# Router on unnormalised rows, membership permuted by products, planning of extra rounds moved among the experts

## The chip, the cores and the metric

The kernel runs on one core of one Trainium2 chip. The metric is device microseconds of one execution. The engines named below are TensorE (PE; PEld is its weight load), VectorE (DVE), ScalarE (ACT), GpSimd (POOL) and SyncE (SP). SP issues the ordinary DMAs, POOL the indirect ones.

## The reference, cut to what matters

One layer: a mixer (convolution beside sparse attention), then a mixture of 32 experts over 1024 tokens of width 1024, four experts per token.

```python
h = h + jnp.concatenate([u, a], axis=-1) @ w_out[l]
xn = rmsnorm(h, norm_ffn_g[l])              # h * rsqrt(mean(h*h) + eps) * gain
logits = xn @ w_router + b_router           # (1024, 32)
top_vals, top_idx = lax.top_k(logits, 4)
gates = jax.nn.softmax(top_vals, axis=-1)
# for each expert e, on the rows xb of its tokens:
gu = xb @ w_gate_up[e] + b_gate_up[e]       # (rows, 2048)
g, u = jnp.split(gu, 2, axis=-1)
g, u = jnp.minimum(g, 7.0), jnp.clip(u, -7.0, 7.0)
y = (g * jax.nn.sigmoid(1.702 * g) * (u + 1)) @ w_down[e] + b_down[e]
h = h + gate * y                            # at the expert's tokens
out = rmsnorm(h, norm_final_g)
```

## The kernel before

All engines are programmed by hand: each has its own instruction list, runs it strictly in order, and waits on semaphores that another engine (or a DMA) raises. The first 780 us compute the mixer and are the same in both kernels. The part that is changed begins with the output projection.

**Tile loop.** The 1024 tokens are 8 tiles of 128 rows. For tile t, PE (`moe_tensor`, L764) multiplies the mixed rows by `w_out`: 16 matrix products of 512 columns, in two parts of 8, the attention half of the inner dimension first and the convolution half second. DVE adds the residual x (L956) and signals `s_h2`. ACT (`root`, L644 and L646) squares the row and takes a root. DVE refines the reciprocal and writes `hn2`, the normalised row with the gain (L968). PE turns `hn2` in eight 128x128 transposes (`turn_hn2`, L740) into two PSUM banks, ACT copies them to SBUF (L656), and PE makes the router's logits of 32 columns (`router`, L749). PE's list at step t is: projection of tile t, `turn_hn2(t - 1)`, `router(t - 2)`. ACT's list at step t is `root(t)`, then the copy of tile t - 1. DVE's `route` (L937 to L945) takes the four largest logits and writes `member`, a 0/1 table of token by expert.

**Parameters.** SP loads the router's weights, constants, biases and two gains (L522 to L525) when the convolution branch is ready, then x again, tile by tile (L527, L538), through one queue in that order.

**Order of the experts.** After the last tile PE counts the tokens per expert (L777), DVE sorts the 32 counts (L978 to L984) into `perm`, PE turns all expert biases into that order (L784, L786), DVE rewrites the tokens' choices as places in the order and builds a permuted `member` (L992 to L997), and PE sums ranks (L795). From the ranks DVE makes `picks` (L931); PE sums a slot list (L802) and spreads it (L808); DVE turns it into row indices (L906 to L909); POOL gathers the rows; DVE transposes them (L1041), and the first expert begins.

**Experts.** `items` are the 32 experts by descending place, with fixed widths of 128 to 192 rows. For item n PE makes 8 gate/up steps j (L834, 32 instructions each), and after them the down product (L842). DVE's `swiglu` (L1068 to L1076) follows each step. After step 2 PE builds the slot list of item n + 1 (L802) from `picks`, which DVE makes after `swiglu` of step 0 (L931). After the down product DVE turns the result back (L1052) and adds it to the gathered rows of h (`add_rows`, L1059). POOL writes these back.

**Extra rounds.** If an expert has more tokens than its width, extra rounds follow. `plan_extras` (L1080 to L1106, DVE, after the last item) works out how many, and raises `s_plan`. Every engine then goes through a loop of 31 rounds that does work only where the number of rounds says so. At the end SP reads h back, ACT and DVE normalise it (L720, L723, L1157 to L1162), and SP stores the output.

## Time and profile before

| | us |
|---|---|
| median of three timed runs | 2569.33 (2567.96 to 2569.72) |
| the profiled execution, its own time | 2568.33 |
| its span, first to last instruction | 2566.5 |
| PE busy in the span | 2400.4 (94%) |
| DVE busy | 1338.3 (52%) |
| ACT busy | 418.6 (16%) |

The span is the time between the first and the last instruction in the trace of one execution; that execution took 1.8 us more than its span. Busy times overlap between engines and can't be added. PE is the engine that is almost always at work.

### The profile page before, as it was taken

To read this page: it belongs to the slowest core of one execution; us is meant where nothing else is said; L and a number is where in the kernel's file an instruction comes from. 1 tells how busy PE (TensorE), PEld (TensorE's weight loads), DVE (VectorE), ACT (ScalarE), POOL (GpSimd) and SP (SyncE) were. 2 spreads that over 40 slices of the span, in tenths; PEclk is the share of its full clock that TensorE was granted. 3 is DMA by queue.
4 is the path that set the end of the run, shared out by engine and by line. 5 is a ranking of instruction groups with operands and counts; after the bars stand their busy time and mean duration, and the time that the engine had idled before them with its cause. 6 is when DMAs were issued, how large, how long until landed. Compare 5 with 4: busy or idle time off the path is not lost.

```text
span 2566.5 us, 38230 instructions
## 1 busy us (share of the span) xinstructions
PE 2400.4 (94%) x15454; PEld 1974.5 (77%) x15454; DVE 1338.3 (52%) x2903; ACT 418.6 (16%) x931; POOL 560.9 (22%) x541
## 2 busy tenths in 40 slices
PE   7899999598999959999999999999999999999990
PEld 5444444244544559999999999999999999999990
DVE  5489999898964353344333333333333333343325
ACT  5250111102331111111111111111111111111111
POOL 0000325300000012233232232232232242232310
PEclk9899999799999969999999999999999999999995
DMA  6000100001004269989899898888888788787823
GB/s 172 34 33 0 66 1 1 5 1 66 1 0 127 82 218 338 330 313 322 307 315 319 298 313 299 299 307 293 287 311 296 268 310 287 277 307 241 298 87 140
DMA packets 226471, 511.26 MB, mean 199 GB/s; under 512 B 33296, under 2 KB 33680, under 8 KB 226256
## 3 DMA queue, kind: packets, MB, share of 16 engines
q1 hardware_dynamic: 204544, 449.31, 50.6%
q0 software_dynamic: 21744, 59.40, 6.4%
q8 instruction: 127, 2.08, 0.3%
q14 instruction: 56, 0.46, 0.1%
HBM read 474.72 MB, written 33.95 MB: 198 GB/s over the span
## 4 chain that ended last, share of the span: by engine, by line
PE 74%; DVE 22%; issue 2%; ACT 1%; DMA 1%; DVEq 0%; SPq 0%; ACTq 0%
PE ps L834 40%; PE ps L842 20%; DVE arena L1705 7%; DVE arena L1733 6%; PE ps L764 3%; PE ps L1394 3%; PE ps L1430 3%; DVE arena L1802 2%; PE ps L1478 1%; DVE arena L1765 1%; PE ps L802 1%; PE ps L749 1%; PE ps L1524 1%; DMA arena<-in_x 1%; DVE arena L1162 0%
## 5 line engine op out<-in xcount | busy, mean ns | idle before, releaser
L834 PE MATMUL ps<-arena 128*128 128x128 f32 (+8 forms) x8192 | 1031.0, 287 | 7.5 <-issue 7.5
L834 PEld LDWEIGHTS ps<-arena 128*128 128x128 f32 x8192 | 1014.5, 191 | 12.4 <-issue 7.5
L842 PE MATMUL ps<-arena 128*128 128x128 f32 (+8 forms) x4096 | 508.9, 286 | 0.0
L842 PEld LDWEIGHTS ps<-arena 128*128 128x128 f32 x4096 | 505.9, 191 | 0.0
L1068 DVE TENSOR_SCALAR arena<-ps,arena 128x128 f32<-128x128 f32 (+8 forms) x256 | 93.8, 366 | 574.1 <-PE ps L834 574.1
L611 POOL DMA_INDIRECT h_scratch<-arena x151 | 162.1, 1074 | 850.9 <-DVE arena L1059 814.7
L593 POOL DMA_INDIRECT arena<-xn_scratch,arena x151 | 144.2, 955 | 541.2 <-DVE arena L909 466.5
L682 ACT ACTIVATE arena<-arena 128x128 f32<-128x128 f32 (+8 forms) x256 | 82.6, 322 | 963.6 <-DVE arena L1068 959.6
L1394 PE MATMUL ps<-arena 128*128 128x512 f32 (+1 forms) x640 | 237.6, 529 | 1.2 <-ACT arena L1307 1.2
L1052 DVE STREAM_TRANSPOSE arena<-arena 128x320 f32<-128x320 f32 (+2 forms) x128 | 62.4, 489 | 333.1 <-ACT arena L691 332.6
L1394 PEld LDWEIGHTS ps<-arena 128*128 128x128 f32 x640 | 109.9, 190 | 114.4 <-issue 112.4
L603 POOL DMA_INDIRECT arena<-h_scratch,arena x151 | 145.3, 962 | 196.5 <-DMA h_scratch<-arena 159.9
L1705 DVE TENSOR_SCALAR_CACHE_REDUCE arena<-arena 128x384 bf16<-128x384 f32 (+2 forms) x192 | 168.9, 942 | 1.1
L1733 DVE SCALAR_TENSOR_TENSOR arena<-arena 128x1024 f32<-128x1024 f32 x120 | 166.2, 1385 | 3.1
L691 ACT ACTIVATE arena<-ps,arena 128x128 f32<-128x128 f32 (+8 forms) x256 | 93.9, 380 | 398.8 <-PE ps L842 397.4
L764 PE MATMUL ps<-arena 128*128 128x512 f32 x256 | 111.7, 594 | 2.1 <-DVE arena L1821 2.1
L1446 PE MATMUL ps<-arena 128*128 128x512 f32 x256 | 110.1, 592 | 1.2 <-ACT arena L1297 1.2
L1446 PEld LDWEIGHTS ps<-arena 128*128 128x128 f32 x256 | 48.6, 190 | 62.8 <-issue 62.8
L764 PEld LDWEIGHTS ps<-arena 128*128 128x128 f32 x256 | 48.0, 190 | 60.3 <-issue 57.4
L1074 DVE TENSOR_TENSOR arena<-arena 128x128 f32<-128x128 f32 (+8 forms) x256 | 78.9, 308 | 29.3
L1041 DVE STREAM_TRANSPOSE arena<-arena 128x256 f32<-128x256 f32 x151 | 82.7, 608 | 19.1 <-DMA arena<-xn_scratch,arena 18.8
L1070 DVE TENSOR_SCALAR arena<-ps,arena 128x128 f32<-128x128 f32 (+8 forms) x256 | 91.4, 357 | 0.0
(269 smaller groups left out, 1787.3 us busy)
## 6 DMA issues: line engine op xcount, KB each, us to landing
arena<-in_w_gate_up SPq DMA_DIRECT2D x128, 2048.0 KB, 14.6
arena<-in_w_down SPq DMA_DIRECT2D x32, 4096.0 KB, 15.7
arena<-in_w_in SPq DMA_DIRECT2D x6, 2048.0 KB, 8.1
arena<-in_x SPq DMA_DIRECT2D x16, 512.0 KB, 6.3
xn_scratch<-arena SPq DMA_DIRECT2D x9, 512.0 KB, 2.6
h_scratch<-arena SPq DMA_DIRECT2D x9, 512.0 KB, 3.6
arena<-in_w_out SPq DMA_DIRECT2D x1, 4096.0 KB, 14.2
arena<-h_scratch SPq DMA_DIRECT2D x8, 512.0 KB, 6.7
```

The lines of the kernel that those rows point to most:

```text
L593: nc.gpsimd.indirect_dma_start(xg[:, i, :], None, x_quarters, bass.IndirectOffsetOnAxis(slot_idx[it.slot][:, i:i + 1], 0)).then_inc(s_gat, 16)
L603: nc.gpsimd.indirect_dma_start(h_rows[:, i, :], None, h_quarters, bass.IndirectOffsetOnAxis(slot_idx[it.slot][:, i:i + 1], 0)).then_inc(s_ ...
L611: nc.gpsimd.indirect_dma_start(h_quarters, bass.IndirectOffsetOnAxis(slot_idx[it.slot][:, i:i + 1], 0), h_rows[:, i, :], None).then_inc(s_ ...
L691: nc.scalar.activation(yT[:, f % 4, 0:it.width], ps[:, 3 + f % 4, 0:it.width], ACT.Identity, bias=biasdT[:, f, place]).then_inc(s_yT, 1)
L764: last = nc.tensor.matmul(wo_banks(t)[:, n, :], mix(k, t), wout[:, k, 512 * n:512 * n + 512], start=(k == CC), stop=(k == CC - 1))
L834: last = nc.tensor.matmul(ps[:, j % 3, a * CAP:a * CAP + w], w_gu[j // 4][:, k, a, c:c + P], xgT[:, k, 0:w], start=(k == 0), stop=(k == KD ...
L842: return nc.tensor.matmul(ps[:, 3 + f % 4, 0:w], w_dn[it.down][:, k, P * f:P * f + P], hT[:, k, 0:w], start=(k == 0), stop=(k == FJ - 1))
L1068: V.tensor_scalar(gmin[:, 0:w], ps[:, j % 3, 0:w], biasT[:, j, place], LIMIT, ALU.add, ALU.min).then_inc(s_glm, 1)
L1394: last = nc.tensor.matmul(ps[:, u % 2, 0:n], hnT[:, k, t * P:t * P + P], w[:, k, 0:n], start=(k == 0), stop=(k == KD - 1))
L1446: last = nc.tensor.matmul(ps[:, bank, :], w[:, k, m * P:m * P + P], hnT[:, k, 512 * n:512 * n + 512], start=(k == 0), stop=(k == KD - 1))
L1705: V.tensor_scalar((ranks.bitcast(BF16), selg)[t % 2][:, 0:w], score[:, t, 0:w], bits[:, t:t + 1], None, op, ALU.add, accum_out=count[:, t: ...
L1733: ins = V.scalar_tensor_tensor(dst, src[:, k:k + SEQ], w[:, k:k + 1], dst, ALU.mult, ALU.add)
```

## The change

PE turns `h` itself rather than `hn2`, so the transposes wait for the residual sum and not for the norm. The gain is multiplied into the router's weights once (`w_rt`, with `gain_cols`), and the row's norm is applied to the logits in `route`. The router's weights and the gain are loaded in 16 pieces that match the order of columns in h. PE's list puts `turn_h(t - 1)` between the two halves of the projection of tile t, and `router(t - 1)` right behind it. The permuted `member` is made by PE (transposes of `member`, then products with `permb`) instead of by DVE, the ranks are summed ahead of the biases, and DVE's work on the tokens' places moves behind the first slot list. The first expert's first half of the gate/up weights comes in two parts. The gates of the first slot list are summed between the first expert's steps. `put_h` waits group by group. The planning of extra rounds is cut in two and put behind the items 1 and 2.

```diff
+        N_PAR, N_BIAS = 22, 2
...
+        def list_step(it):
+            return 4 if isinstance(it.n, int) and it.n == 0 else 2
...
+        def load_first(sp, e):
+            for q in range(2):
+                for a in range(2):
+                    sp.dma_start(w_gu[0][:, :, a, 256 * q:256 * q + 256], wgu_src[e, :, :, a, 256 * q:256 * q + 256]
+                                 ).then_inc(s_w0[q], 16)
...
                 sp.wait_ge(s_uo, 2 * CC)
-                for dst, src in ((w_rt, w_router[0].rearrange("(k p) e -> p k e", p=P)),
-                                 (ramps, consts[:, K_IOTA:K_IOTA + CAP + 3 * NE]),
+                for f in range(4):
+                    for h in range(2):
+                        sp.dma_start(w_rt[32 * f:32 * f + 32].rearrange("p (g h) e -> p g h e", h=2)[:, :, h, :],
+                                     w_router[0].rearrange("(h f g c) e -> f h c g e", h=2, f=4, g=4)[f, h]).then_inc(s_par, 16)
+                        sp.dma_start(gain_cols[32 * f:32 * f + 32].rearrange("p (g h) -> p g h", h=2)[:, :, h],
+                                     norm_ffn_g[0].rearrange("(h f g c) -> f h c g", h=2, f=4, g=4)[f, h]).then_inc(s_par, 16)
+                for dst, src in ((ramps, consts[:, K_IOTA:K_IOTA + CAP + 3 * NE]),
...
-                load_half(sp, e, 0)
                 if n == 0:
+                    load_first(sp, e)
                     sp.wait_ge(s_bT, 1)
                 else:
+                    load_half(sp, e, 0)
                     sp.wait_ge(s_gu, FJ * n)
                 load_half(sp, e, 1)
...
             def put_h(it):
-                pool.wait_ge(s_add, it.groups_before + it.groups)
-                carry(it)
                 for i in range(it.groups):
+                    pool.wait_ge(s_add, it.groups_before + (i + 1))
+                    carry(it)
                     nc.gpsimd.indirect_dma_start(h_quarters, bass.IndirectOffsetOnAxis(slot_idx[it.slot][:, i:i + 1], 0),
                                                  h_rows[:, i, :], None).then_inc(s_put, 16)
...
+            act.wait_ge(s_mtp, 1)
+            nc.scalar.activation(memberT, ps[0:NE, 6, :].bitcast(BF16), ACT.Copy).then_inc(s_mT, 1)
...
+                    if isinstance(it.n, int) and it.n == 0 and j == 1:
+                        act.wait_ge(s_listg, 1)
+                        copy_list(it, 3)
+                    if later and j == list_step(it) + 1:
...
-            def turn_hn2(t):
-                pe.wait_ge(s_hn2, t + 1)
+            def turn_h(t):
+                pe.wait_ge(s_h2, t + 1)
                 if t:
                     pe.wait_ge(s_h2T, t)
...
             def router(t):
                 pe.wait_ge(s_h2T, t + 1)
                 if t >= 2:
                     pe.wait_ge(s_lgt, t - 1)
+                if t == 0:
+                    pe.wait_ge(s_wrt, 1)
...
-            for t in range(NT + 2):
+            for t in range(NT + 1):
                 if t < NT:
                     if t >= 2:
                         pe.wait_ge(s_h2, t - 1)
                     pe.wait_ge(s_aT, HEADS if t == 0 else 2 * HEADS)
-                    for part in (range(CC, KD), range(CC)):
-                        if part[0] == 0 and t % 4 == 0:
-                            pe.wait_ge(s_uo, CC * (1 + t // 4))
-                        for n in range(2):
-                            for k in part:
-                                last = nc.tensor.matmul(wo_banks(t)[:, n, :], mix(k, t), wout[:, k, 512 * n:512 * n + 512],
-                                                        start=(k == CC), stop=(k == CC - 1))
+                    for n in range(2):
+                        for k in range(CC, KD):
+                            nc.tensor.matmul(wo_banks(t)[:, n, :], mix(k, t), wout[:, k, 512 * n:512 * n + 512],
+                                             start=(k == CC), stop=False)
+                if t >= 1:
+                    turn_h(t - 1)
+                if t < NT:
+                    if t % 4 == 0:
+                        pe.wait_ge(s_uo, CC * (1 + t // 4))
+                    for n in range(2):
+                        for k in range(CC):
+                            last = nc.tensor.matmul(wo_banks(t)[:, n, :], mix(k, t), wout[:, k, 512 * n:512 * n + 512],
+                                                    start=False, stop=(k == CC - 1))
                     last.then_inc(s_wo, 1)
-                if t == 1:
-                    pe.wait_ge(s_par, 16 * N_PAR)
-                if 1 <= t <= NT:
-                    turn_hn2(t - 1)
-                if t >= 2:
-                    router(t - 2)
+                if t >= 1:
+                    router(t - 1)
...
+            for t in range(NT):
+                last = nc.tensor.transpose(ps[0:NE, 6, :].bitcast(BF16)[:, t * P:t * P + P], member[:, t, :], identb)
+            last.then_inc(s_mtp, 1)
             pe.wait_ge(s_perm, 1)
             nc.tensor.matmul(ps[0:1, 5, 0:NE], tok[0:NE, 0, 0:1], perm[0:NE, :], start=True, stop=True).then_inc(s_ord, 1)
+            pe.wait_ge(s_perm, 2)
+            pe.wait_ge(s_mT, 1)
+            for t in range(NT):
+                last = nc.tensor.matmul(ps[:, 6, t * NE:t * NE + NE], memberT[:, t * P:t * P + P], permb[0:NE, :],
+                                        start=True, stop=True)
+            last.then_inc(s_mp, 1)
+            pe.wait_ge(s_mem2, 1)
+            for t in range(NT + 1):
+                last_of = min(t, NT - 1)
+                for s in range(last_of + 1):
+                    own = s == t
+                    last = nc.tensor.matmul(ps[:, 7, t * NE:t * NE + NE], upperb if own else onesb, member[:, s, :],
+                                            start=(s == 0), stop=(s == last_of))
+            last.then_inc(s_rank, 1)
...
             for j in range(2 * FJ):
...
-            pe.wait_ge(s_mem2, 1)
...
+                if isinstance(n, int) and n == 0 and j < 4:
+                    pe.wait_ge(s_w0[j // 2], 32)
+                elif j == 0:
+                    pe.wait_ge(s_wgu[0], n * 32)
+                elif j == 4:
+                    pe.wait_ge(s_wgu[1], n * 32 + 32)
...
-            pe.wait_ge(s_rows, 1)
-            place0 = items[0].place
-            sum_slots(items[0], 3, lambda t: slot_rows[:, t, place0, 3:LIST_COLS]).then_inc(s_listg, 1)
-            pe.wait_ge(s_lcopy, 2)
-            spread_slots(items[0], 3, 3).then_inc(s_spreadg, 1)
...
             for it in items:
                 for j in range(FJ):
                     gate_up(it, j)
-                    if j == 2 and it.n + 1 < NE:
+                    if it.n == 0 and j == 0:
+                        pe.wait_ge(s_rows, 1)
+                        pe.wait_ge(s_tok, 1)
+                        sum_slots(it, 3, lambda t: slot_rows[:, t, it.place, 3:LIST_COLS]).then_inc(s_listg, 1)
+                    if it.n == 0 and j == 1:
+                        pe.wait_ge(s_lcopy, 2)
+                        spread_slots(it, 3, 3).then_inc(s_spreadg, 1)
+                    if j == list_step(it) and it.n + 1 < NE:
                         later = items[it.n + 1]
                         sum_list(later, lambda t: slot_rows[:, t, later.place, :])
-                    if j == 3 and it.n + 1 < NE:
+                    if j == list_step(it) + 1 and it.n + 1 < NE:
                         spread_list(items[it.n + 1])
...
             def route(t):
                 dve.wait_ge(s_rt, t + 1)
-                V.tensor_tensor(logits[:, t, :], ps[:, 6 + t % 2, 0:NE], b_rt, ALU.add).then_inc(s_lgt, 1)
+                V.scalar_tensor_tensor(logits[:, t, :], ps[:, 6 + t % 2, 0:NE], rstd2[:, t:t + 1], b_rt, ALU.mult, ALU.add
...
+            V.tensor_tensor(w_rt, w_rt, gain_cols.unsqueeze(2).to_broadcast([P, KD, NE]), ALU.mult).then_inc(s_wrt, 1)
...
-                if t >= 3:
-                    route(t - 3)
+                if t >= 2:
+                    route(t - 2)
...
-                    dve.wait_ge(s_h2tp, t - 1)
...
+            V.tensor_scalar(permb, number, place_col, None, ALU.is_equal).then_inc(s_perm, 1)
+            dve.wait_ge(s_ord, 1)
+            V.tensor_scalar(order_i[0:1, :], ps[0:1, 5, 0:NE], 0.25, None, ALU.mult).then_inc(s_order, 1)
+            dve.wait_ge(s_mp, 1)
+            V.tensor_copy(member.rearrange("p t e -> p (t e)"), ps[:, 6, 0:NT * NE]).then_inc(s_mem2, 1)
...
+            make_picks(items[0], ranks_of(items[0]), s_pick)
+            dve.wait_ge(s_spread, 1)
+            take_rows(items[0])
...
-            link(V.tensor_tensor(wide[:, 0:2], onehot[:, 0:2], onehot[:, 2:4], ALU.add))
-            V.tensor_tensor(member, wide[:, 0], wide[:, 1], ALU.add).then_inc(s_mem2, 1)
...
+            turn_x(items[0])
...
-            dve.wait_ge(s_spreadg, 1)
-            take_gates(items[0])
...
-            def plan_extras():
+            def count_extras():
...
+            def place_extras():
...
-                    if later and j == 0:
+                    if it.n == 0 and j == 1:
+                        dve.wait_ge(s_spreadg, 1)
+                        take_gates(it)
+                    if later and j == (0 if it.n else 1):
                         make_picks(later, ranks_of(later), s_pick)
-                    if later and j == 3:
+                    if later and j == list_step(it) + 1:
                         take_list(later)
                 if later:
                     turn_x(later)
                 for m in range(KD // 2):
                     turn_y(it, m)
                 add_rows(it)
-            plan_extras()
+                if it.n == 1:
+                    count_extras()
+                if it.n == 2:
+                    place_extras()
             dve.wait_ge(s_plan, 1)
             total = dve.value_load(n_items[0:1, 0:1], min_val=0, max_val=EXTRA)
             with dve.Fori(0, EXTRA) as i:
```

The next rows are PE's list for tile 3 of the kernel before. L764 is the projection, L740 the transposes of tile 2, L749 the router's product of tile 1.

```order
L764 MATMUL ps<-arena 128x512 [waits attn_written,h_written]
L764 MATMUL ps<-arena 128x512 x15
L740 MATMUL ps<-arena 128x128 [waits hn2T_written,hn2_written]
L740 MATMUL ps<-arena 128x128 x7
L749 MATMUL ps<-arena 128x32 [waits hn2T_written]
L749 MATMUL ps<-arena 128x32 x7
```

And this is PE's list for tile 2 of the changed kernel. L788 and L797 are the two halves of the projection, L766 the transposes of tile 1, L777 the router's product of tile 1.

```order
L788 MATMUL ps<-arena 128x512 [waits attn_written,h_written]
L788 MATMUL ps<-arena 128x512 x7
L766 MATMUL ps<-arena 128x128 [waits hT_written,h_written]
L766 MATMUL ps<-arena 128x128 x7
L797 MATMUL ps<-arena 128x512 x8
L777 MATMUL ps<-arena 128x32 [waits hT_written]
L777 MATMUL ps<-arena 128x32 x7
```

The router's product of a tile has moved from the step two tiles later to the step one tile later, and stands directly behind the second half of that step's projection.

These are ACT's rows in the changed kernel from the copy of tile 0 (L680) on: square and root of tile 2 (L668, L670), copy of tile 1, square and root of tile 3. The kernel before has the same rows in the same order (L644, L646, L656).

```order
L680 ACTIVATE arena<-ps 128x1024 [waits h_transposed]
L668 ACTIVATE arena<-arena 128x1024 [waits h_rms,h_written]
L670 ACTIVATE arena<-arena 128x1 [waits h_squares]
L680 ACTIVATE arena<-ps 128x1024 [waits h_transposed]
L668 ACTIVATE arena<-arena 128x1024 [waits h_rms,h_written]
L670 ACTIVATE arena<-arena 128x1 [waits h_squares]
```

Nothing moved on ACT here: the copy of tile t - 1 (semaphore `hT_written`) stands behind the square and root of tile t, and the square waits for `h_written` of tile t.

The next two pieces are PE's list behind the last tile, first before: count (L777), order (L780), biases (L784, L786), ranks (L795), first slot list (L802).

```order
L777 MATMUL ps<-arena 128x32 [waits membership_ready]
L777 MATMUL ps<-arena 128x32 x7
L780 MATMUL ps<-arena 1x32 [waits expert_places_ready]
L784 MATMUL ps<-arena 128x32 [waits h_written,bias_rows_loaded]
L784 MATMUL ps<-arena 128x32 x15
L786 MATMUL ps<-arena 128x32 x8
L795 MATMUL ps<-arena 128x32 [waits placed_membership_ready]
L795 MATMUL ps<-arena 128x32 x43
L802 MATMUL ps<-arena 3x160 [waits picks_ready]
L802 MATMUL ps<-arena 3x160 x7
```

The same place in the changed kernel: count (L806), transposes of the membership (L809), order (L812), its product with the permutation (L816), ranks (L824), biases (L830, L832), first slot list (L839).

```order
L806 MATMUL ps<-arena 128x32 [waits membership_ready]
L806 MATMUL ps<-arena 128x32 x7
L809 MATMUL ps<-arena 32x128 x8
L812 MATMUL ps<-arena 1x32 [waits expert_places_ready]
L816 MATMUL ps<-arena 128x32 [waits membership_turned_copied,expert_places_ready]
L816 MATMUL ps<-arena 128x32 x7
L824 MATMUL ps<-arena 128x32 [waits placed_membership_ready]
L824 MATMUL ps<-arena 128x32 x43
L830 MATMUL ps<-arena 128x32 [waits h_written,bias_rows_loaded]
L830 MATMUL ps<-arena 128x32 x15
L832 MATMUL ps<-arena 128x32 x8
L839 MATMUL ps<-arena 3x160 [waits picks_ready]
```

The ranks have moved ahead of the biases; the first slot list stands behind both in either kernel.

The last piece is DVE's list at the start of item 2 in the changed kernel: L1134 to L1136 are the last rows of the first part of the planning, L1110 to L1118 `swiglu` of step 0, L974 the picks for item 3.

```order
L1134 TENSOR_TENSOR arena<-arena 128x31 [waits vector_step]
L1135 TENSOR_SCALAR arena<-arena 128x31 [waits vector_step]
L1136 TENSOR_SCALAR arena<-arena 128x31 [waits vector_step]
L1110 TENSOR_SCALAR arena<-ps,arena 128x136 [waits hidden_written,gate_up_summed,vector_step]
L1112 TENSOR_SCALAR arena<-ps,arena 128x136
L1116 TENSOR_TENSOR arena<-arena 128x136 [waits swiglu_step,sigmoid_ready]
L1118 SCALAR_TENSOR_TENSOR arena<-arena 128x136 [waits swiglu_step]
L974 TENSOR_TENSOR arena<-arena 128x8x160 [waits slot_list_summed]
```

The planning stood behind item 31 before; its first part (23 rows) now stands ahead of item 2's first `swiglu`, its second part (9 rows) ahead of item 3's.

## Rows read from the trace of the kernel before

**Rows 1.** The page, part 4: the chain that ended last, by engine.

```profile
PE 74%; DVE 22%; issue 2%; ACT 1%; DMA 1%; DVEq 0%; SPq 0%; ACTq 0%
```

**Rows 2.** The chain through the loop over token tiles: start us, us, what.

```profile
804.08 13.73 PE ps L764 x32
817.81 0.88 PE ps L740 x8
818.69 1.71 PE ps L749 x16
...
885.98 13.83 PE ps L764 x32
```

**Rows 3.** Timeline, token tile 2: first and last step between projection and copied tile.

```profile
817.85 1.23 DVE L956 TENSOR_TENSOR arena<-ps,arena 128x1024 f32<-128x1024 f32 x1 [9.41 <-PE ps L764]
...
820.49 1.00 ACT L656 ACTIVATE arena<-ps 128x1024 f32<-128x1024 f32 x1
```

**Rows 4.** The chain ahead of the first residual sum.

```profile
787.48 0.43 SPq L525
...
787.96 7.85 DMA arena<-in_x
...
795.93 1.23 DVE arena L956
```

**Rows 5.** The chain from the last token tile to the first slot list.

```profile
905.55 1.42 PE ps L740 x8
906.97 6.68 PE ps L749 x32
...
919.77 6.96 PE ps L784 x32
...
930.15 1.30 PE ps L795 x44
...
934.68 1.24 PE ps L802 x8
```

**Rows 6.** Busy us and instructions of five engines in stretches; PEclk, DMA share, GB/s.

```profile
594.00:596.00 2.00, 2.00 (x7) 1.07 (x7) 0.00 (x0) 0.68 (x2) 0.00 (x0) 0.61 1.01 403
906.00:908.00 2.00, 2.00 (x13) 2.00 (x11) 1.13 (x5) 1.00 (x1) 0.00 (x0) 0.54 0.85 340
956.00:958.00 2.00, 2.00 (x13) 2.00 (x13) 0.00 (x0) 0.00 (x0) 0.00 (x0) 0.66 1.02 406
```

**Rows 7.** Timeline of PE: where it begins again after a wait.

```profile
588.70 1.03 PE L1484 MATMUL ps<-arena 128*24 128x128 bf16 x8 [5.21 <-DVE arena L1777]
...
953.57 13.21 PE L834 MATMUL ps<-arena 128*128 128x136 f32 x96 [7.49 <-issue]
```

**Rows 8.** Timeline from the second to the third and fourth expert.

```profile
1048.19 2.07 DVE L1059 SCALAR_TENSOR_TENSOR arena<-arena 128x256 f32<-128x256 f32 x5
...
1050.86 0.36 DVE L1068 TENSOR_SCALAR arena<-ps,arena 128x136 f32<-128x136 f32 x1 [0.61 <-PE ps L834]
...
1052.15 1.48 DVE L931 TENSOR_TENSOR arena<-arena 128x1280 bf16<-128x1280 f32 x1
...
1058.17 0.72 PE L802 MATMUL ps<-arena 128*6 128x160 bf16 x8
...
1103.90 0.72 PE L802 MATMUL ps<-arena 128*6 128x160 bf16 x8
```

**Rows 9.** Timeline of the tail.

```profile
2506.71 0.18 DVE L1080 TENSOR_TENSOR arena<-arena 128x32 f32<-128x32 f32 x1
...
2515.84 0.18 DVE L1094 TENSOR_SCALAR arena<-arena 128x31 f32<-128x31 f32 x1
...
2522.77 0.19 DVE L1106 TENSOR_TENSOR arena<-arena 128x31 f32<-128x31 f32 x1
...
2542.83 1.06 ACT L720 ACTIVATE arena<-arena 128x1024 bf16<-128x1024 f32 x1 [38.30 <-DMA arena<-h_scratch]
...
2545.99 0.16 DVE L1157 RECIPROCAL arena<-arena 128x1 f32<-128x1 f32 x1 [23.02 <-ACT arena L723]
```

More of the change, by code:

```diff
@@ L333, in build @@
         hn2 = [at(VV + 4096 * b, [D]) for b in range(2)]
-        hn2T = [at(VV + 8192 + 4096 * b, [KD, P]) for b in range(2)]
+        h2T_sb = [at(VV + 8192 + 4096 * b, [KD, P]) for b in range(2)]
         gain2 = at(VV + 16384, [D])
@@ L368, in build @@
         member = at(o, [NT, NE], BF16); o += 512
+        permb = at(o, [NE], BF16); o += 64
+        gain_cols = col(KD)
         counts, key, place, place_diag, perm = (col(NE) for _ in range(5))
@@ L404, in build @@
         picks = at(MT + 12288, [NT, CAP], BF16)
+        memberT = at(VV + 18432, [SEQ], BF16, rows=(0, NE))
         slot_list = at(VV + 16384, [GMAX * P], BF16, rows=(0, LIST_COLS))
@@ L424, in build @@
         s_count = sem("experts_counted")
+        s_mtp = sem("membership_turned")
+        s_mT = sem("membership_turned_copied")
+        s_mp = sem("membership_placed")
         s_perm = sem("expert_places_ready")
@@ L443, in build @@
         s_wgu = [sem(f"gate_up_loaded{q}") for q in range(2)]
+        s_w0 = [sem(f"first_gate_up_loaded{q}") for q in range(2)]
         s_wdn = [sem(f"down_loaded{b}") for b in range(2)]
@@ L694, in moe_scalar @@
             act.wait_ge(s_list, 1)
-            copy_list(items[0], 3)
-            act.wait_ge(s_listg, 1)
-            act.wait_ge(s_spread, 1)
             copy_list(items[0], 3)
@@ L788, in moe_tensor @@
             last.then_inc(s_bT, 1)
-            pe.wait_ge(s_mem2, 1)
-            for t in range(NT + 1):
-                last_of = min(t, NT - 1)
-                for s in range(last_of + 1):
-                    own = s == t
-                    last = nc.tensor.matmul(ps[:, 7, t * NE:t * NE + NE], upperb if own else onesb, member[:, s, :],
-                                            start=(s == 0), stop=(s == last_of))
-            last.then_inc(s_rank, 1)
             def sum_slots(it, n_cols, rows):
@@ L970, in moe_vector @@
                 ins.then_inc(s_hn2, 1)
-            for t in range(NT - 3, NT):
+            for t in range(NT - 2, NT):
                 route(t)
@@ L1014, in ranks_of, with turn_x @@
                 return placed[:, :, it.place:it.place + 1]
+            def turn_x(it):
+                dve.wait_ge(s_gat, (it.groups_before + it.groups) * 16)
+                if not (isinstance(it.n, int) and it.n == 0):
+                    dve.wait_ge(s_gu, it.n * FJ)
+                for i in range(it.groups):
+                    V.transpose(xgT[:, :, 32 * i:32 * i + 32], xg[:, i, :].rearrange("p (b j) -> p j b", j=KD)
+                                ).then_inc(s_xgT, 1)
             make_picks(items[0], ranks_of(items[0]), s_pick)
@@ L1018, in moe_vector @@
             take_rows(items[0])
+            every = onehot.rearrange("p j t e -> p (j t) e")
+            wide3 = wide.rearrange("p j t e -> p (j t) e")
+            place_flat = place_of_token.rearrange("p j t -> p (j t)")
+            for b in range(2):
+                dve.wait_ge(s_hst[b], 8 * NT)
+            link(V.tensor_tensor(wide3, every, place.unsqueeze(1).to_broadcast([P, TOPE * NT, NE]), ALU.mult))
+            link(V.tensor_reduce(place_flat, wide3, AX, ALU.add))
+            link(V.tensor_tensor(every, number.unsqueeze(1).to_broadcast([P, TOPE * NT, NE]),
+                                 place_flat.unsqueeze(2).to_broadcast([P, TOPE * NT, NE]), ALU.is_equal))
             gate_big = gates.rearrange("p t j -> p j t").unsqueeze(3).to_broadcast([P, TOPE, NT, NE])
@@ L1031, in moe_vector @@
             link(V.memset(yT, 0.0))
-            dve.wait_ge(s_spreadg, 1)
-            take_gates(items[0])
-            def turn_x(it):
-                dve.wait_ge(s_gat, (it.groups_before + it.groups) * 16)
-                if not (isinstance(it.n, int) and it.n == 0):
-                    dve.wait_ge(s_gu, it.n * FJ)
-                for i in range(it.groups):
-                    V.transpose(xgT[:, :, 32 * i:32 * i + 32], xg[:, i, :].rearrange("p (b j) -> p j b", j=KD)
-                                ).then_inc(s_xgT, 1)
             def turn_y(it, m):
@@ L1106, in plan_extras @@
                 V.tensor_tensor(item_off, item_off, item_round, ALU.add).then_inc(s_plan, 1)
-            turn_x(items[0])
             dve.wait_ge(s_bTc, 3)
@@ L1114, in moe_vector @@
                     swiglu(it, here, j)
-                    if later and j == 0:
+                    if it.n == 0 and j == 1:
+                        dve.wait_ge(s_spreadg, 1)
+                        take_gates(it)
+                    if later and j == (0 if it.n else 1):
                         make_picks(later, ranks_of(later), s_pick)
-                    if later and j == 3:
+                    if later and j == list_step(it) + 1:
                         take_list(later)
```

27 lines of the change are left out of this document (8 added, 19 removed).

## Prediction

> **What bounds the kernel now.** I read the page first: the chain that ended last is PE for 74% and DVE for 22% [rows 1], so PE's list decides, and DVE where PE waits for it. Then I followed the chain in order of time through the three stretches that the change touches. In the tile loop PE has no gap: projection 13.73 us, transposes 0.88, router 1.71, next projection [rows 2], a period of some 16.4 us with the 13.8 of a later projection. The timeline of one tile shows what runs beside it: the residual sum starts as the projection ends, and the copied transposes are there at 820.49 + 1.00 = 821.49 [rows 3]. PE needs neither before its next step, so this chain of 3.7 us is hidden today. Between the last tile and the first expert PE and DVE wait for each other. In the tail PE is done, and DVE's planning and its loop of 31 rounds end last.
>
> **The clock.** PEclk is 1.00 (2.4 GHz) in the tile loop and falls to one half (1.2 GHz) behind it: in the slice from 906 it is 0.54, after PE had done the narrow router products and then waited until 905.55 [rows 5, 6]. At the half clock two routers take 6.68 us, 3.34 each against 1.71 [rows 2, 5]. It comes back only under wide products: PE starts the first expert at 953.57 and the slice from 956 has 0.66, so full clock from about 957.4, 3.8 us later; in another place PE starts at 588.70 and is at 0.61 in the slice from 594, about 6.9 us later [rows 6, 7].
>
> **Start of the loop.** The router's weights and gain are 16 DMAs instead of one. They stand ahead of x in SP's queue, and SP issues a DMA every 0.48 us [rows 4]. 15 x 0.48 = 7.1 us, so x lands 7.1 later and the first residual sum moves from 795.93 to 803.0, ending at 804.3. Below nothing is excluded, as the same queue carries all pieces; at the upper end the small pieces take longer than an issue, and I allow 5 us more, as a guess. PE has done the first half of projection 1 by about 795.6 (804.08 less a first transposing and 6.9) and waits in `turn_h(0)` for 8.7 us, so it resumes at the half clock: 1.42 for the transposes [rows 5], 6.9 for the second half, 1.7 for the clock. Projection 1 ends at 814.3.
>
> **Each further tile.** `router(t - 1)` stands directly behind the second half of projection t. It needs ACT's copy of tile t - 1, which stands in ACT's list behind the square of tile t, which needs the residual sum of tile t, which needs projection t. So the hidden chain comes into PE's path: from 817.81 (projection's end) to 821.54, 3.7 us of idle PE per tile [rows 2, 3], six times. What is late next is the first half of the next projection, which stands behind the router in PE's list.
>
> After each such wait comes the narrow router, the same pattern as ahead of the fall at 906, so I take the clock to fall every time. The price: router 3.34 instead of 1.71, plus half of the time that wide products need to bring the clock back, 3.8/2 = 1.9, so 3.5; I take 3.4. Its bounds are 0 (the clock holds) and 1.6 + 6.9/2 = 5.1. A tile is then 16.4 + 3.7 + 3.4 = 23.5 us. Projection 7 ends at 814.3 + 6 x 23.5 = 955.3 against 885.98 + 13.83 = 899.8 before.
>
> By the Trainium skill, page TensorE: Matmul & The Clock Gate, section HAM oscillation, a kernel whose matmul bursts are cut by waits restarts at the half clock in every round. The rows agree in the one such place of this loop, at 906. Its example spends 1.67 us per round at the half clock; half of that lost would make the price 0.84 instead of 3.4 and the total about 2598, as an estimate from that page.
>
> **Behind the loop.** Before, the last router ended 913.65 - 899.8 = 13.9 us behind the last projection. Now it is 3.7 for the chain, 3.34 router, 1.42 transposes, 1.05 copy, 3.34 router: 12.9. The routing is thus 55.5 - 1.0 = 54.5 us later. This is the largest term.
>
> **Order of the experts.** Before, the first slot list came at 934.68, behind 10.4 us of biases (919.77 to 930.15), 1.3 of ranks and 3.1 of DVE [rows 5]. Now ranks go first, but PE's list still has the biases ahead of the slot list. From the same point: 0.2 for `permb`, 0.5 for eight narrow products, 0.5 for DVE's copy, 1.3 ranks, 10.4 biases: 12.9 against 14.9 us, and DVE's 3.1 are hidden behind the biases. That is 2.0 saved, not the 9 by which the ranks are earlier. Weights and gather start earlier by the same or more, so the halved weight loads gain nothing: the first expert waits for gathered rows, not for weights. DVE's moved work on places lies in the wait for the gather. If that cover were gone it would cost about 4 us. The summing of gates between the first steps of expert 0 costs PE 0.7 like a slot list [rows 8] and a small spread, 1.0 in all. `put_h` by groups moves a transfer that nobody waits for on the path: nothing.
>
> **Planning among the experts.** DVE's first part took 2506.71 to 2516.0, 9.3 us, the second until 2522.96, 6.9 [rows 9]. Behind item 1 DVE is free at 1048.19 + 2.07 = 1050.26; `swiglu` and picks take 1050.86 to 1053.63, 2.8 us; PE asks for the picks at 1058.17 [rows 8]. Now the picks come at 1050.26 + 9.3 + 2.8 = 1062.4: PE waits 4.2 us. One item later everything is 45.73 later (1103.90), the picks at 1105.7: 1.8 us. The first wait is long enough that the clock may fall: 1.9/2 to 3.4, I take 1.7. DVE has much idle time in an item, but not in this place of it.
>
> **Tail.** The loop of 31 rounds starts when DVE is through with its adds at 2506.8 instead of 2522.96. DVE's first step behind it, 2545.99, moves by as much, as the rest is ready: ACT's square at 2542.83 came 19.9 us after the planning [rows 9], so from its own end at 2504.5 ACT is there by about 2524.4, while DVE's loop ends near 2529.7. The saving is 16.2 us. If instead something else held the tail, it would be between 0 and 16.2.
>
> **The sum**, on the profiled execution's 2568.33: +54.5 - 2.0 + 1.0 + 4.2 + 1.8 + 1.7 - 16.2 = +45.0, so 2613.3; the median of the timed runs is 1.0 above that execution. I predict 2613.
>
> **Rivals.**
> - The clock holds. For it: today each tile has 2.6 us of narrow work and the clock stays at 1.00. Against it: 3.7 us of idleness now adjoin it, more than the 3.1 ahead of the fall at 906 (905.55 less 899.8 + 2.6). Then 6 x 3.4, 1.7 and 3.8 behind the loop go: 2587.
> - The wait at the router is hidden after all (not slower): if ACT's copy of tile t - 1 ran ahead of the square of tile t, PE would find it done. 6 x (3.7 + 3.4) = 42.6 go: 2570. The order of ACT's list speaks against it. It decides where wait and clock cost under 0.5 us per tile.
> - The tail doesn't move, because SP's reading of h or another engine's loop sets it: +16, 2629. Against it: ACT's bound above.
>
> **How the numbers follow.** Forecast 0.75, its own range 2597 to 2626 (clock price per tile 0.8, half of the router's 1.6, to 5.1, or the queue longer by up to 5 us); clock holds 0.12; wait hidden 0.05; tail unmoved 0.05; the rest 0.03 is faster by ways that I don't see. The range 2586 to 2626 takes in the forecast and the held clock. 0.2% or about 5 us is what a measurement of this kernel can tell from no change. Slower: 0.75 + 0.12 + 0.05 = 0.92; within: 0.05; faster: 0.03.
>
> **What would show it.** In the changed profile: PE idle for 3.7 us ahead of each router product, released by ACT's copy; PEclk near 0.5 at each start of a projection; a tile period of 23 to 24 us; the first residual sum at about 803; waits of 4 and 2 us ahead of the slot lists in items 2 and 3; DVE's last stage starting as soon as its loop is through. I am wrong if PE's projections follow each other without those waits.

## The result and the profile after

The changed kernel takes 2609.66 us (median of 4 runs, 2608.25 to 2611.68), the kernel before beside it 2569.52 us. The ratio is 1.0161, with an interval of 1.0148 to 1.0174: slower by about 40 us. The profiled execution took 2608.25 us, its span is 2606.6 us, against 2568.33 and 2566.5 before; the accounts below are made on the two spans, +40.1.

The page of the changed kernel: the granted clock in 40 slices of 65 us, and the chain by engine.

```profile
PEclk9899999799998877999999999999999999999996
...
PE 73%; DVE 22%; issue 2%; ACT 1%; DMA 0%; SPq 0%; DVEq 0%; ACTq 0%
```

The shares of the chain are those of [rows 1] almost to the digit, and tell nothing of the loss. The clock's row does point at the place: its slices 13 to 16, from 782 to 1043 us, read 8, 8, 7 and 7. Those are the loop over token tiles and the start of the experts. (The 8 and the 7 ahead of 782 lie in the mixer, which is unchanged.)

So I followed the chain of the changed kernel from the loop's start (start us, us, what; SPq is SP issuing a DMA).

```profile
784.39 0.43 SPq L537
...
792.93 6.35 DMA arena<-in_x
...
799.41 1.24 DVE arena L1001
...
811.21 1.24 DVE arena L1001
...
812.47 1.16 ACT arena L668 x2
...
813.95 0.92 ACT arena L680
...
814.91 2.58 PE ps L777 x16
817.49 9.71 PE ps L788 x16
...
828.07 6.88 PE ps L797 x16
```

Ahead of x there are 15 more issues in SP's queue, 0.475 us apart, and the residual sum comes at 799.41 instead of 795.93 [rows 4]. The mixer ended 2.0 us earlier in this execution, so counted from SP's first issue the sum is 5.5 us later. Then each tile has a stretch in which PE does nothing: DVE's sum (L1001), ACT's squares (L668), ACT's copy (L680), and only then the router (L777). Before, the same steps ran beside PE [rows 2, 3]. PE's timeline gives the wait in the brackets (idle us before, releaser). The first row is the wait for the first residual sum, the other is the second wait ahead of a router; the first of these, at 814.91, was 3.73:

```profile
800.69 1.97 PE L766 MATMUL ps<-arena 128*128 128x128 f32 x8 [6.98 <-DVE arena L1001]
...
838.67 2.46 PE L777 MATMUL ps<-arena 128*128 128x32 f32 x16 [3.74 <-ACT arena L680]
```

The clock in three stretches of 2 us behind the first wait ahead of a router (busy us and instructions of PE, PEld, DVE, ACT, POOL; PEclk; DMA share; GB/s):

```profile
816.00:818.00 2.00, 2.00 (x9) 1.78 (x9) 1.31 (x5) 0.00 (x0) 0.00 (x0) 0.52 0.15 61
...
820.00:822.00 2.00, 2.00 (x4) 0.96 (x3) 0.00 (x0) 0.00 (x0) 0.00 (x0) 0.50 0.15 57
...
824.00:826.00 2.00, 2.00 (x6) 0.95 (x5) 0.00 (x0) 0.00 (x0) 0.00 (x0) 1.00 0.00 0
```

The router runs into a clock that falls to 0.50, and the first half of the next projection (L788) takes 9.71 us, until the clock is back at 1.00. The second half, at full clock, takes 6.88. From one end of a projection to the next it is 23.77, 23.77, 22.07, 23.62, 23.73 and 23.72 us, 23.45 in the mean, against about 16.4 [rows 2].

Behind the loop the chain goes on so (same columns):

```profile
961.71 3.63 PE ps L777 x16
...
972.37 1.36 PE ps L824 x44
973.73 6.96 PE ps L830 x32
980.69 3.41 PE ps L832 x16
984.11 1.17 PE ps L839 x8
...
1002.06 6.47 PE ps L875 x32
```

Ranks (L824) now come before the biases (L830, L832), but the slot list (L839) still stands behind both. Compared with [rows 5], from the last router's end to the slot list it is 984.11 - 965.34 = 18.8 us, against 21.0.

The timeline of the items 2 and 3 (line L839 is the slot list, L974 the picks, L1136 the end of the planning's first part):

```profile
1109.50 0.18 DVE L1136 TENSOR_SCALAR arena<-arena 128x31 f32<-128x31 f32 x1
...
1111.01 1.48 DVE L974 TENSOR_TENSOR arena<-arena 128x1280 bf16<-128x1280 f32 x1
...
1112.55 0.80 PE L839 MATMUL ps<-arena 128*6 128x160 bf16 x8 [3.90 <-DVE arena L974]
1113.28 5.51 PE L875 MATMUL ps<-arena 128*128 128x136 f32 x32
...
1161.55 0.72 PE L839 MATMUL ps<-arena 128*6 128x160 bf16 x8 [1.58 <-DVE arena L974]
```

Against [rows 8], where PE asked for the list and had it, it waits 3.90 and 1.58 us for DVE's picks.

The tail's timeline:

```profile
2562.78 1.67 DVE L1101 SCALAR_TENSOR_TENSOR arena<-arena 128x256 f32<-128x256 f32 x4
...
2575.37 1.06 ACT L746 ACTIVATE arena<-arena 128x1024 bf16<-128x1024 f32 x1 [13.18 <-issue]
...
2585.92 0.16 DVE L1206 RECIPROCAL arena<-arena 128x1 f32<-128x1 f32 x1 [21.47 <-ACT arena L749]
```

Against [rows 9] DVE goes from its last adds (L1101) straight into the loop of rounds; the planning that stood between is gone. DVE's idleness of 21.47 us is this loop, since its branches are not counted as busy, and ACT's square, begun at 2575.37, is long done when the root's correction starts at 2585.92.

The account, stage by stage, from the two traces:

```
stage                                            before    after    difference
this part of the program begins (SP, us)         784.55   782.58      -2.0
from there to the end of projection 7            115.26   169.29     +54.0
to the end of the last router                     13.84    13.47      -0.4
to the start of the first expert                  39.92    36.72      -3.2
to the start of the third expert (item 2)         93.38    95.30      +1.9
item 2 to item 3                                  45.73    51.33      +5.6
item 3 to PE's end                              1411.48  1413.13      +1.65
PE's end to the end of the span                   62.34    44.78     -17.6
sum                                                                  +40.0
```

The first row is the unchanged mixer, which differed by 2.0 us between these two executions.

### The profile page after: what moved, and what is told of

Read it like the earlier page. It is cut to its first block, busy times and chain, and to the rows that moved or that the text cites. A ratio compares the mean times of both kernels' runs of the same rounds, so it can differ in the third digit from the quotient of the medians.

```text
span 2606.6 us, 38272 instructions
## 1 busy us (share of the span) xinstructions
PE 2423.3 (93%) x15455; PEld 1988.0 (76%) x15470; DVE 1338.5 (51%) x2904; ACT 418.8 (16%) x932; POOL 562.2 (22%) x541
## 4 chain that ended last, share of the span: by engine, by line
PE 73%; DVE 22%; issue 2%; ACT 1%; DMA 0%; SPq 0%; DVEq 0%; ACTq 0%
PE ps L875 38%; PE ps L883 19%; DVE arena L1754 7%; DVE arena L1782 6%; PE ps L1443 3%; PE ps L1479 3%; PE ps L788 2%; PE ps L797 2%; DVE arena L1851 2%; PE ps L1527 1%; PE ps L777 1%; DVE arena L1814 1%; PE ps L839 1%; PE ps L1573 0%; DMA arena<-in_x 0%
## 5 line engine op out<-in xcount | busy, mean ns | idle before, releaser
L875 PEld LDWEIGHTS ps<-arena 128*128 128x128 f32 x8192 | 1016.9, 191 | 20.8 <-issue 15.7
L883 PEld LDWEIGHTS ps<-arena 128*128 128x128 f32 x4096 | 505.9, 191 | 0.0
L1110 DVE TENSOR_SCALAR arena<-ps,arena 128x128 f32<-128x128 f32 (+8 forms) x256 | 93.8, 367 | 563.2 <-PE ps L875 562.9
L1443 PEld LDWEIGHTS ps<-arena 128*128 128x128 f32 x640 | 109.9, 190 | 114.4 <-issue 112.4
L1495 PE MATMUL ps<-arena 128*128 128x512 f32 x256 | 110.1, 592 | 1.2 <-ACT arena L1346 1.2
L1495 PEld LDWEIGHTS ps<-arena 128*128 128x128 f32 x256 | 48.6, 190 | 62.8 <-issue 62.8
L1118 DVE SCALAR_TENSOR_TENSOR arena<-arena 128x128 f32<-128x128 f32 (+8 forms) x256 | 78.9, 308 | 8.8
L1527 PE MATMUL ps<-arena 128*128 128x512 f32 (+3 forms) x192 | 80.0, 510 | 1.5 <-DVE arena L1814 1.4
```

What stands on the lines that cost most here:

```text
L875: last = nc.tensor.matmul(ps[:, j % 3, a * CAP:a * CAP + w], w_gu[j // 4][:, k, a, c:c + P], xgT[:, k, 0:w], start=(k == 0), stop=(k == KD ...
L883: return nc.tensor.matmul(ps[:, 3 + f % 4, 0:w], w_dn[it.down][:, k, P * f:P * f + P], hT[:, k, 0:w], start=(k == 0), stop=(k == FJ - 1))
L1110: V.tensor_scalar(gmin[:, 0:w], ps[:, j % 3, 0:w], biasT[:, j, place], LIMIT, ALU.add, ALU.min).then_inc(s_glm, 1)
L1443: last = nc.tensor.matmul(ps[:, u % 2, 0:n], hnT[:, k, t * P:t * P + P], w[:, k, 0:n], start=(k == 0), stop=(k == KD - 1))
L1495: last = nc.tensor.matmul(ps[:, bank, :], w[:, k, m * P:m * P + P], hnT[:, k, 512 * n:512 * n + 512], start=(k == 0), stop=(k == KD - 1))
L1527: last = nc.tensor.matmul(bank, q_pad[h % 2][:, h // 2, t * P:t * P + P], kT[:, h // 2, k0:k0 + w], start=False, stop=True)
```

## The experiments

**The theory** is the prediction's: the order of ACT's list turns a hidden chain into a wait of 3.7 us per tile, and the wait takes the clock down for 3.3 more. **The rivals** were: the clock falls for another reason and the wait alone is the loss, or the loss is x's late landing; the biases are not what holds the slot list; the tail came from something other than the planning. Of the runs, those of the copy, the clock and the planning stand beside a kernel before of 2567.95 us (median of 13), the others beside 2568.79 (median of 7).

**ACT copies tile t - 1 before it squares tile t.** Two lines of ACT's list change places, nothing else:

```diff
             for t in range(NT + 1):
-                if t < NT:
-                    root(t, s_h2, (s_sq2, s_rms2))
                 if t >= 1:
...
                     nc.scalar.activation(h2T_sb[(t - 1) % 2].rearrange("p a b -> p (a b)"), flat(4, 2), ACT.Copy
                                          ).then_inc(s_h2T, 1)
+                if t < NT:
+                    root(t, s_h2, (s_sq2, s_rms2))
```

> The changed kernel with one edit: in ACT's list the copy of the transposed tile t - 1 stands ahead of the square and root of tile t. Theory (the router waits for ACT's list): the six waits of 3.7 us and the half clock behind them go, the tile period falls from 23.5 to 16.4 us, so 6 x 7.1 = 42 us, and some 7 us behind the last tile, so about 2560 us (2555 to 2566), less than the kernel before. Rival (the loop is long because it starts late and at the half clock, and the wait only moves to the transposes or to DVE): 2600 us or more.

Measured: 2561.45 us, ratio to the kernel before 0.9974 [0.9964, 0.9984], so 48 us less than the changed kernel. Its chain in the loop:

```profile
813.50 1.71 PE ps L777 x16
...
823.03 6.87 PE ps L797 x16
829.89 1.71 PE ps L777 x16
```

The router follows the projection without a gap, takes 1.71 us again, and the period is 829.89 - 813.50 = 16.39 us. The granted clock is 1.00 in every stretch from 810 to 910. The wait and the low clock go together with the order of two lines in ACT's list. This is the decisive run: with this one order put right, the rest of the change is a gain of 6.5 us.

**The clock kept up, the wait left in.** Four products of 448 columns, whose result is never read, stand ahead of each router:

```diff
+                if 1 <= t < NT:
+                    for k in range(4):
+                        nc.tensor.matmul(ps[:, 6 + (t - 1) % 2, 64:512], mix(CC + k, t), wout[:, CC + k, 0:448],
+                                         start=True, stop=True)
                 if t >= 1:
                     router(t - 1)
```

> The changed kernel with four extra wide products ahead of each router product of tiles 0 to 6, into unused columns of its bank, about 3.0 us of work in a wait of 3.7 us; their result is never read. Theory (the wait makes the clock fall, and the clock costs 3.3 us per tile on top of the wait): the wait stays, PEclk stays at 1.00 in the tiles 2 to 7, about 20 us go in the loop and 2 to 3 behind it, so 2587 us (2583 to 2592). Rival (the clock falls for the narrow router products, or the wait alone makes the whole loss): 2610 us, no change.

Measured: 2588.84 us, 1.0076 [1.0059, 1.0093], 20.8 us less than the changed kernel. Chain, below it PE's timeline of the same router (L802 are the four products), and one stretch of 2 us in the projection behind the router before this one (columns as above):

```profile
837.86 1.97 PE ps L777 x16
839.84 6.95 PE ps L788 x16
...
858.26 1.97 PE ps L777 x16
```

```profile
833.96 3.17 PE L802 MATMUL ps<-arena 128*128 128x448 f32 x8
837.86 1.97 PE L777 MATMUL ps<-arena 128*128 128x32 f32 x16 [0.73 <-ACT arena L680]
```

```profile
820.00:822.00 2.00, 2.00 (x6) 0.83 (x5) 1.27 (x6) 0.00 (x0) 0.00 (x0) 1.00 0.88 354
```

The router still starts 3.7 us behind the projection, but the four products fill 3.17 us of that and PE is idle for 0.73 us only. PEclk stays at 1.00, and the first half of the projection is back at 6.95 us. The period is 858.26 - 837.86 = 20.40 us, 3.05 less than the changed kernel's. Six of these are 18.3; and the last router ends 10.5 us behind projection 7 (936.14 to 946.68) instead of 13.47, 2.9 less. The six periods together lose 6 x (23.45 - 16.4) = 42.3 us: some 18 to 20 of these are the clock's, and the waits, 6 x 3.73 = 22.4, make the rest. The rival that the wait alone makes the loss is out. Nor does the narrow router alone bring the clock down, since it stands here, and in the run with the copy first, as it did. No run has the idle wait without a narrow product behind it in this loop; behind the planning's first wait, of 3.90 us, products of 160 and 136 columns follow, and there the clock fell too (0.50 from 1114 to 1116).

**x first in SP's queue.** The three loads of x go ahead of the parameters, and DVE's wait for the parameters, its product with the gain and three small preparations go behind the first residual sum:

```diff
+                sp.wait_ge(s_head, 2 * HEADS)
+                for t in range(3):
+                    sp.dma_start(x_again[t], x_t[t]).then_inc(s_xr[t], 16)
...
-            dve.wait_ge(s_par, 16 * N_PAR)
-            V.tensor_tensor(w_rt, w_rt, gain_cols.unsqueeze(2).to_broadcast([P, KD, NE]), ALU.mult).then_inc(s_wrt, 1)
```

> The changed kernel with x again loaded ahead of the router's weights, gains and constants in SP's queue, and DVE's wait for these parameters behind the first residual sum. Theory (x behind 15 more issues makes PE wait 7 us and start at the half clock): the first transposes start about 7 us earlier and run at full clock, 9.7 us less than the changed kernel's 2609.7, about 2600 us (2597 to 2604); the six later waits stay. Rival (PE would wait there for something else, the parameters above all): 2609 us, no change.

Measured: 2604.21 us, 1.0139 [1.0122, 1.0156], 5.5 us less than the changed kernel, where 9.7 was expected. Timeline at the loop's start:

```profile
795.93 1.04 PE L766 MATMUL ps<-arena 128*128 128x128 f32 x8
...
802.65 0.42 DVE L1000 TENSOR_TENSOR arena<-arena 128x256 f32<-128x256 f32 x1 [12.16 <-DMA arena<-in_norm_final_g]
...
806.47 1.21 DVE L996 TENSOR_TENSOR arena<-ps,arena 128x1024 f32<-128x1024 f32 x1
...
810.16 2.13 PE L777 MATMUL ps<-arena 128*128 128x32 f32 x9 [6.32 <-ACT arena L680]
```

PE's first wait is gone: the first transposes run at 795.93 in 1.04 us. But now the parameters are late, DVE stands until 802.65 for the last of them, the residual sum of the next tile is queued behind that wait and runs only at 806.47, and the first router comes after 6.32 us of idleness instead of 3.73. About 2.6 us of the gain went into this new wait. As for the rival, the order in SP's queue gives back 5.5 of the 40 us, so x's landing isn't the loss.

**Biases behind the slot list,** on PE, and their copies behind the list's on ACT:

```diff
-            pe.wait_ge(s_bias, 16 * N_BIAS)
-            pe.wait_ge(s_h2, NT)
-            for j in range(2 * FJ):
...
             spread_slots(items[0], 3, 0).then_inc(s_spread, 1)
...
+            pe.wait_ge(s_bias, 16 * N_BIAS)
+            pe.wait_ge(s_h2, NT)
+            for j in range(2 * FJ):
...
```

> The changed kernel with the biases turned behind the first slot list on PE and copied behind it on ACT. Theory (the slot list, not the ranks, sets the start of the first expert, and it waits for the biases on PE): the list comes 7 us earlier and the first expert with it, 2602.5 us (2600 to 2606). Rival (weights or the gather's own traffic set the start of the first expert): 2609 us, no change.

Measured: 2602.56 us, 1.0134 [1.0117, 1.015], 7.1 us less. Chain behind the ranks:

```profile
977.22 1.24 PE ps L829 x8
...
979.52 6.88 PE ps L905 x32
...
990.78 3.82 issue
994.60 6.90 PE ps L865 x32
```

The slot list is at 977.22 instead of 984.11 and the first expert at 994.60 instead of 1002.06. The biases (10.3 us) now lie in the wait for the gathered rows, of which the chain leaves 3.82 us behind ACT's copies of them. This is the gain that summing the ranks first could not bring, as long as the biases stayed ahead in PE's list.

**The first half of the weights whole again:** two transfers instead of four, and the old waits.

```diff
-                    load_first(sp, e)
+                    load_half(sp, e, 0)
...
```

> The changed kernel with the first expert's first half of the gate/up weights in two transfers again instead of four, waited for as one. Theory (the first expert waits for gathered rows, its weights are there long before): no change, 2609.7 us (2607 to 2612). Rival (the smaller parts cost, or the early part is what lets PE start): 2 us or more either way.

Measured: 2610.37 us, 1.0162 [1.0145, 1.0179], no difference beyond the interval. Parting these loads neither gains nor costs anything that can be told.

**The planning alone,** in the kernel before, cut in two behind the items 1 and 2 as the change does it, with the same change of its scratch buffer:

```diff
-            plan_extras()
...
+                if it.n == 1:
+                    count_extras()
+                if it.n == 2:
+                    place_extras()
```

> The kernel before with one part of the change: the planning of extra rounds cut in two behind items 1 and 2. Theory: the tail gives back 17.6 us, the waits for the picks of items 3 and 4 take 4 and 2 us and the clock 1.7, so 10.3 us less than before, 2559 us (2557 to 2562). Rival 1 (the planning is free among the experts): 2552 us. Rival 2 (the tail is set by something else in the kernel before): 2570 us or more.

Measured: 2558.57 us, 0.9961 [0.9947, 0.9975], 9.4 us less than before. The two slot lists in PE's timeline:

```profile
1062.81 0.72 PE L802 MATMUL ps<-arena 128*6 128x160 bf16 x8 [4.11 <-DVE arena L931]
...
1111.86 0.72 PE L802 MATMUL ps<-arena 128*6 128x160 bf16 x8 [1.58 <-DVE arena L931]
```

The gain and both waits appear without the rest of the change: 4.11 and 1.58 us here, against 3.90 and 1.58 in the changed kernel.

**The planning in ten pieces** (the expectation counts nine), also in the kernel before: one piece behind each `swiglu` of the later steps of the items 1 to 3, where DVE is idle.

```diff
                 for j in range(FJ):
                     swiglu(it, here, j)
+                    if 1 <= it.n <= 5 and j >= 4:
+                        next(planning, None)
```

> The kernel before with the planning in nine pieces of at most 2.5 us, one behind swiglu of each of the steps 4 to 7 of the items 1 to 3. Theory (DVE has room in an item behind the picks, only not ahead of them): the tail's 17.6 us come without waits, 2552 us (2550 to 2555). Rival (DVE's work among the experts is on PE's path wherever it stands): 2559 us or more, as with two pieces.

Measured: 2551.45 us, 0.993 [0.9914, 0.9947], 16.5 us less than before. The slot list of item 2 on PE, and DVE's tail:

```profile
1059.34 0.72 PE L802 MATMUL ps<-arena 128*6 128x160 bf16 x8
...
2506.29 1.67 DVE L1059 SCALAR_TENSOR_TENSOR arena<-arena 128x256 f32<-128x256 f32 x4
2529.42 0.16 DVE L1170 RECIPROCAL arena<-arena 128x1 f32<-128x1 f32 x1 [21.46 <-ACT arena L723]
```

The list carries no wait any more, nor does the next one, and the tail is as short as in the changed kernel: 2529.42 - 2506.29 = 23.13 us from the last adds to the root's correction, there 2585.92 - 2562.78 = 23.14.

**All four together,** in the changed kernel: copy first, x first, biases behind the list, planning in pieces.

> The changed kernel with four edits together: copy ahead of the square on ACT, x loaded first, biases behind the first slot list, planning in nine pieces. Theory (the losses are separate and add): 2609.7 less 48 (measured), 9.7, 7 and 7.1 (measured as the difference of the two ways to plan), about 2537 us (2530 to 2545), faster than the kernel before by 1.2%. Rival (one cover is used twice, as when x comes first and PE then waits for the parameters): 2545 us or more.

Measured: 2537.86 us, 0.9879 [0.9863, 0.9896]: 31 us less than the kernel before and 72 less than the changed one. Chain of the loop, and the first expert's start:

```profile
797.07 6.87 PE ps L796 x16
803.94 1.71 PE ps L776 x16
...
938.52 6.79 PE ps L865 x32
```

No step of the loop waits, the first router follows the first projection at once, and the first expert starts at 938.52, against 953.57 [rows 7]. With the copy first, the late parameters that spoiled the x-first run cost nothing that the chain shows, since the router no longer waits behind the second residual sum.

## Why the prediction was right, and which terms were off

The forecast was 2613 us, the measurement 2609.66. The sum was made on the profiled execution, 2613.3 against 2608.25 measured; with the 1.0 us from there to the median it would have been 2614. The mechanism was the one forecast, and the sizes stand so:

- **Start of the loop and tiles: +55.5 forecast, +54.0 measured.** The 15 issues took 15 x 0.475 = 7.1 us (with the 0.48 of the working it would be 7.2), but x landed 6.35 us behind its issue instead of 7.85 [rows 4]. So the residual sum was 1.6 us less late than forecast, and PE waited 6.98 us for it instead of 8.7. The transposes behind that wait took 1.97 us instead of 1.42, 0.5 more, and the mean period of 23.45 instead of 23.5 took 0.3 off.
- **The wait per tile: 3.7 forecast, 3.73 to 3.74 measured.** The releaser is ACT's copy each time, and the run with the copy first shows that its place in ACT's list makes the wait.
- **The clock per tile: 3.4 forecast, 23.45 - 16.4 - 3.73 = 3.3 measured.** It falls in every tile. The routers take 2.35 to 3.62 us, 1.3 above 1.71 in the mean, and the first halves 8.25 to 9.83, 2.0 above 6.95. The run with wide products gives 3.05 of it back, since its router still takes 1.97. By the Trainium skill, page TensorE: Matmul & The Clock Gate, section HAM oscillation, waits between bursts of products bring the half clock back in each round. The traces agree: behind each of the six waits of 3.73 us the granted clock is 0.50. The estimate of 0.84 us per tile worked out from its example is a quarter of the 3.3 measured, and the measurement decides.
- **Behind the loop: -1.0 forecast, -0.4 measured.** Both routers there ran at the half clock, 3.25 and 3.63 us where 3.34 was forecast, and the transposes took 1.77 instead of 1.42.
- **Order of the experts: -2.0 forecast, -3.2 measured, and the gates between the steps +1.0 forecast, +1.9 measured.** The list came 2.3 us earlier (18.8 us behind the last router, not 21.0); the other 0.9 lies between it and the first expert, 17.95 us against 18.89, and no run parts that. Of the 1.9, the first expert's own list and spread are 0.65 + 0.21 us, close to the 1.0 forecast; most of the rest is the clock, which came back some 5 us behind the first expert's start (0.50 up to 1006, 0.69 from 1006 to 1008) where it was 3.8 before, so that the first 32 products took 6.47 us. The two errors cancel but for 0.3, by luck.
- **Planning: waits of 4.2 and 1.8 forecast, 3.90 and 1.58 measured, and the clock at the first 1.7 forecast.** The stage between item 2 and item 3 grew by 5.6: the wait, and 1.5 us in the 32 products behind it, 5.51 us where the same 32 took 3.97 before (5.9 forecast for both).
- **Tail: -16.2 forecast, -17.6 measured.** The term was mis-sized by 1.4, at the loop's start: its first round came 0.9 us behind the planning's last row before (2523.83 against 2522.96), and comes 0.7 us ahead of the end of the last adds now (2563.76 against 2564.45). Behind the last round both kernels need 0.4 us to the root's correction.
- The 2.0 us by which the mixer ended earlier in the profiled execution stood in no term; it is the largest part of the difference between +45.0 and +40.0, ahead of the loop's 1.5 and the tail's 1.4. It goes with the execution and not with the change: SP's first issue behind the mixer, which is the same in all ten traces, lies between 782.58 and 785.67 us, and in the run with whole halves, otherwise the changed kernel, at 784.66.

My expectations of the experiments missed once, with x first: I had not seen that the second residual sum stands behind DVE's wait for the parameters.

Of x's earlier landing a part goes with the longer queue. From x's issue to the residual sum it is 7.97, 7.21 and 7.15 us in the three traces with the queue of the kernel before, and 6.45 to 6.68 in the five where x stands behind the 15 more issues. The means are 0.9 apart; most of the rest of the 1.5 is the one execution that the prediction was read from. What stays open is why the clock came back later in the first expert, and what the 0.9 us between the first slot list and the first expert are.

## What to carry to other kernels

A step that is made to depend on a newer result must be checked against the list of every engine on its way: here the copy that PE waits for stood one place behind a step of the next tile, and two lines' order was worth 48 us. Look at what a wait of PE costs behind it as well: the waits of 3.7 us here cost nearly as much again in products that ran at the half clock, the wait of 1.58 us cost only itself. Work moved from the tail into idle time is free only if it is cut to fit the idle gaps: the same planning gained 9 us in two pieces and 16.5 us in ten.

## What the runs showed of the hardware

- Four products of 448 columns that filled 3.17 us of a wait of 3.7 us kept the clock at 1.00 through the router and the projection behind it; without them it fell to 0.50 in the same place, in each tile.
- In the changed kernel the clock fell to 0.50 behind the planning's wait of 3.90 us too, and the 32 products there took 5.51 us instead of 3.97; behind the wait of 1.58 us it stayed at 1.00.
- The 10.4 us of biases (L830 and L832), with PE busy without a gap, ran at a granted clock of 0.50 from 974 to 984; the wide products of a projection had it back at 1.00 some 8 us after the router began (814.91 to about 823).
- DVE's loop of rounds that find no work costs 21.5 us of the tail in the changed kernel (2564.4 to 2585.92), 0.71 us a round, and PE has been done for all of it.
